# Decay rows in a matmul of their own, and up-chunks grouped with their own down-projection

**Profile.** One profiled execution on the slowest core, in us unless ns is written; L12 is line 12 of the kernel. 1 busy time (PEld: TensorE's weight loads), 2 busy tenths in 40 slices (PEclk: granted clock), 3 DMA queues, 4 the chain that ended last, 5 costly groups with the idle time before them and its releaser, 6 DMA issues.

```text
span 2470.0 us, 26192 instructions
## 1 busy us (share of the span) xinstructions
PE 2326.7 (94%) x10864; PEld 1877.8 (76%) x10864; DVE 1138.1 (46%) x1777; ACT 872.4 (35%) x1346; POOL 362.9 (15%) x319
## 2 busy tenths in 40 slices
PE   7778999999988989999999889999999999999998
PEld 6446888888856668888887757888878788878777
DVE  4873434434224545333345465555233346555443
ACT  4643412223123643222233265553322234233242
POOL 1300201112100002011031301333001111000021
PEclk9699999999999999999999999999999999999999
DMA  3202233232251002232345205224344333333231
GB/s 121 102 1 84 87 102 94 94 99 94 86 170 59 1 18 90 98 103 86 102 92 75 31 9 63 57 50 70 70 80 94 100 92 93 105 86 99 81 93 61
DMA packets 218882, 197.04 MB, mean 80 GB/s; under 512 B 5216, under 2 KB 211500, under 8 KB 218637
## 3 DMA queue, kind: packets, MB, share of 16 engines
q1 hardware_dynamic: 216748, 189.70, 29.1%
q0 software_dynamic: 1504, 5.51, 0.7%
q10 hardware_dynamic: 513, 0.17, 0.0%
HBM read 190.65 MB, written 4.72 MB: 79 GB/s over the span
## 4 chain that ended last, share of the span: by engine, by line
PE 81%; DVE 10%; ACT 6%; DMA 2%; issue 1%; POOL 0%; SPq 0%; POOLq 0%; ACTq 0%; DVEq 0%
PE bank L519 23%; PE bank L521 23%; PE bank L520 22%; PE bank L2088 4%; PE bank L2274 2%; ACT nsa_room L810 1%; DVE weight_lo L505 1%; PE bank L693 1%; PE bank L846 1%; DVE nsa_room L798 1%; DVE dsa_latents L1159 1%; DVE small L1157 1%; DVE nsa_room L822 1%; ACT dsa_softmax L810 1%; PE bank L1025 1%
## 5 line engine op out<-in xcount | busy, mean ns | idle before, releaser
L519 PE MATMUL bank<-h_hi,weight_hi 128*128 128x512 f32 (+1 forms) x1576 | 623.7, 396 | 22.8 <-DVE weight_lo L505 16.2
L521 PE MATMUL bank<-h_hi,weight_lo 128*128 128x512 f32 (+1 forms) x1576 | 618.9, 393 | 0.0
L520 PE MATMUL bank<-h_lo,weight_hi 128*128 128x512 f32 (+1 forms) x1576 | 618.7, 393 | 0.0
L505 DVE TENSOR_TENSOR weight_lo<-weight_raw,weight_hi 128x2048 fp32r<-128x2048 f32 (+2 forms) x183 | 387.1, 2116 | 402.0 <-ACT weight_hi L496 402.0
L496 ACT ACTIVATE weight_hi<-weight_raw 128x2048 fp32r<-128x2048 f32 (+2 forms) x183 | 321.4, 1756 | 372.3 <-PE bank L521 331.7
L519 PEld LDWEIGHTS bank<-h_hi,weight_hi 128*128 128x128 f32 (+1 forms) x1576 | 299.2, 190 | 89.0 <-issue 17.8
L521 PEld LDWEIGHTS bank<-h_hi,weight_lo 128*128 128x128 f32 (+1 forms) x1576 | 298.7, 190 | 64.6
L520 PEld LDWEIGHTS bank<-h_lo,weight_hi 128*128 128x128 f32 (+1 forms) x1576 | 299.4, 190 | 61.9
L519 PE MATMUL bank<-hidden_hi,weight_hi 128*128 128x512 f32 x512 | 201.8, 394 | 0.0
L521 PE MATMUL bank<-hidden_hi,weight_lo 128*128 128x512 f32 x512 | 200.7, 392 | 0.0
L520 PE MATMUL bank<-hidden_lo,weight_hi 128*128 128x512 f32 x512 | 198.7, 388 | 0.0
(11 more groups left out here) (408 smaller groups left out, 3191.4 us busy)
## 6 DMA issues: line engine op xcount, KB each, us to landing
weight_raw<-in_w_down SPq DMA_DIRECT2D x40, 1024.0 KB, 5.1
weight_raw<-in_w_up SPq DMA_DIRECT2D x32, 1024.0 KB, 5.4
weight_raw<-in_w_up SPq DMA_DIRECT2D x44, 512.0 KB, 5.1
weight_raw<-in_w_in SPq DMA_DIRECT2D x20, 1024.0 KB, 8.9
weight_raw<-in_w_in SPq DMA_DIRECT2D x26, 512.0 KB, 7.0
weight_raw<-in_w_kv_shared SPq DMA_DIRECT2D x6, 1024.0 KB, 4.9
weight_raw<-in_w_branch SPq DMA_DIRECT2D x6, 1024.0 KB, 5.0
weight_raw<-in_a_w_o SPq DMA_DIRECT2D x4, 1024.0 KB, 5.3
```

The lines of the kernel that those rows point to most:

```text
L505: dve.e.tensor_tensor(split_flat(v, 1), raw_flat(v), f32(split_flat(v, 0)), ALU.subtract).then_inc(*split.mark(("unit", v)))
L519: pe.e.matmul(o, w[0], x[0], start=start, stop=False)
L520: pe.e.matmul(o, w[0], x[1], start=False, stop=False)
L521: return pe.e.matmul(o, w[1], x[0], start=False, stop=stop)
```

**Timings so far.**

| what | value |
|---|---|
| time, median of 3 runs | 2471.87 us (2471.85 to 2475.63) |
| time of the profiled execution, its span | 2471.87 us, 2470.0 us |
| busy: PE, PEld, DVE, ACT, POOL | 94%, 76%, 46%, 35%, 15% |
| share of the chain that ended last: PE, DVE, ACT, DMA, issue | 81%, 10%, 6%, 2%, 1% |
| granted PE clock, mean | 0.972 |

**Reference program.**

```python
def forgetting_attention(q, k, v, f_logit, b_f, q_gain, k_gain):      # 8 heads of 64
    q = rmsnorm_2(q, q_gain).transpose(0, 2, 1, 3)
    k = rmsnorm_2(k, k_gain).transpose(0, 2, 1, 3)
    ...
    cum_f = jnp.cumsum(log_f, axis=1).transpose(0, 2, 1)
    ...
        s = jnp.einsum('bhqd,bhkd->bhqk', q[:, :, start:end], k[:, :, :end]) * scale
        s = s + cum_f[:, :, start:end, None] - cum_f[:, :, None, :end]
    ...
# in hybrid_layer, with D_FF_2 = 2816 (22 chunks of 128):
    u = causal_dwconv(rmsnorm_2(x, g_ffn) @ w_up, ffn_conv_w)
    u_gate, u_val = jnp.split(u, 2, axis=-1)
    x = x + (jax.nn.silu(u_gate) * u_val) @ w_down
```

**Modification.** In the attention, a tile of logits becomes two matmuls that add into one bank: the head's 64 rows, then 40 decay rows. The right-hand decay rows of a head are made by DVE at the head of its turn, in one of two buffers; POOL's part, the arrays for odd heads and the second instruction of the head scaling are gone, and PE waits for the last head scaling before the first logits. `final_factor` moves to another buffer. In the feed-forward stage the shift by one is gone: chunks 0 to 7, down, 8 to 15, down, 16 to 21, down; the weights are loaded in that order.

```diff
-def ffn_ups(s):
-    first, width = ffn_groups()[s]
-    return range(first + (s > 0), min(first + width + 1, FF2_CHUNKS))
...
     for s, (first, width) in enumerate(ffn_groups()):
-        for c in ffn_ups(s):
+        for c in range(first, first + width):
...
-                for rows in (slice(0, 64), slice(64, P)):
-                    dst = fox_head(t) if rows.start == 0 else (odd_q if t < 4 else odd_k)[:, t % 4, :]
-                    dve.e.scalar_tensor_tensor(dst[rows], fox_head(t)[rows], column("fox_q_gain_2" if t < 4 else "fox_k_gain_2")[rows],
-                                               banks.of("fox_factor", t)[rows], ALU.mult, ALU.mult
-                                               ).then_inc(*mix.dve.mark(("fox_scaled", t)))
+                dve.e.scalar_tensor_tensor(fox_head(t), fox_head(t), column("fox_q_gain_2" if t < 4 else "fox_k_gain_2"),
+                                           banks.of("fox_factor", t), ALU.mult, ALU.mult).then_inc(*mix.dve.mark(("fox_scaled", t)))
...
-        final_factor = fd
+        per_head = [fd, fe]
+        final_factor = y_sc[:, 0, :]
 
         def fox_tensor(pe):
+            pe.wait_ge(*mix.dve.when("fox_scaled", 7))
             for h in range(FOX_HEADS + 2):
...
-                    q, k = (odd_q, odd_k) if h % 2 else (fq, fk)
-                    pe.wait_ge(*fox.pool.when("rows", h))
+                    half = 64 * (h % 2)
+                    pe.wait_ge(*fox.dve.when("row", h))
 
                     def tile(i, bank):
                         S = (i + 1) * P
-                        return pe.e.matmul(bank, q[:, h // 2, i * P:S], k[:, h // 2, 0:S], start=True, stop=True)
+                        pe.e.matmul(bank, fq[half:half + 64, h // 2, i * P:S], fk[half:half + 64, h // 2, 0:S], start=True,
+                                    stop=False)
+                        return pe.e.matmul(bank, fu[half:half + 40, i * P:S], per_head[h % 2][half:half + 40, 0:S], start=False,
+                                           stop=True)
...
                 if h < FOX_HEADS:
+                    if h > 1:
+                        dve.wait_ge(*fox.pe.when("logits", h - 2, NT - 1))
+                    dve.e.tensor_scalar(per_head[h % 2], fl, const[:, C_FOXSEL + h:C_FOXSEL + h + 1], None, ALU.mult
+                                        ).then_inc(*fox.dve.mark(("row", h)))
                     for i in range(NT):
                         att_fox.vector_max(dve, h, i, causal_tile(i))
...
-        def fox_pool(pool):
-
-            pool.wait_ge(*mix.dve.when("left"))
-            pool.wait_ge(*mix.dve.when("right"))
-            for h in range(FOX_HEADS):
-                t, rows = h // 2, slice(0, 64) if h % 2 else slice(64, P)
-                q, k = (odd_q, odd_k) if h % 2 else (fq, fk)
-                pool.wait_ge(*mix.dve.when("fox_scaled", t))
-                pool.wait_ge(*(fox.pool.last() if h else mix.pool.when("fox_wide", 7)))
-                pool.e.tensor_copy(q[rows, t, :], fu[rows]).then_inc(*fox.pool.mark())
-                pool.wait_ge(*mix.dve.when("fox_scaled", 4 + t))
-                pool.wait_ge(*fox.pool.last())
-                pool.e.tensor_scalar(k[rows, t, :], fl[rows], const[rows, C_FOXSEL + h:C_FOXSEL + h + 1], None, ALU.mult
-                                     ).then_inc(*fox.pool.mark(("rows", h)))
...
-                    g = c // NC
-                    if g > 1:
-                        act.wait_ge(*tile_full.when("ffn_down", g - 2, NC - 1))
-                    act.e.activation(ffn_hidden[g % 2][0][:, c % NC, :], conv_bufs[(2 * c + 1) % 6], ACT.Copy
+                    if s > 1:
+                        act.wait_ge(*tile_full.when("ffn_down", s - 2, NC - 1))
+                    act.e.activation(ffn_hidden[s % 2][0][:, c - first, :], conv_bufs[(2 * c + 1) % 6], ACT.Copy
                                      ).then_inc(*ffn.act.mark(("hidden", c)))
...
-                        elif c > ffn_ups(s)[0]:
+                        elif c > first:
                             gather(c - 1)
...
-                gather(ffn_ups(s)[-1])
+                gather(first + width - 1)
```

More of the change, by code:

```diff
@@ L1694, in build_program @@
         fv = step(4 * T, NT, T)
-        odd_q, odd_k = y_sc, step(28 * T, 4, T)
         fl, fe, fu, fd = (step((8 + n) * T, T) for n in range(4))
@@ L2474, in dn_pool @@
             pool.wait_ge(*fox.act.when("fox_out", FOX_HEADS - 1))
-            pool.wait_ge(*fox.pool.when("rows", FOX_HEADS - 1))
             for dst, name in ((a_log, "dn_a_log_2"), (dt_bias, "dn_dt_bias_2")):
@@ L2915, in pool_program @@
             mix_pool(pool)
-            fox_pool(pool)
             dn_pool(pool)
```

**Outcome.** Slower: a run takes 2.5% more time than it did.

| | before | after |
|---|---|---|
| time, median | 2473.36 us | 2535.18 us (2530.89 to 2539.95) |
| ratio, 95% interval | 1 | 1.0253 (1.024 to 1.0267) |
| span of the profiled execution | 2470.0 us | 2534.0 us |
| granted PE clock, mean | 0.972 | 0.961 |

The kernel is 62 us slower. The profiled executions differ by 64 us. Laid beside each other at the same instructions, they part in three stretches: 5.8 us are lost ahead of the attention heads, where the change does nothing; 41.1 us from there to the product of head 6 with the values (the first of the last two heads' products); 16.9 us from the first up-chunk to the last hidden chunk of the third group. The delta-rule, merge and output stages in between and behind add less than half a microsecond.

A forecast was written before the change was run, and what follows sets the result against it. The prediction took the attention heads as bound by an ACT-DVE loop that PE's logits would enter, the first two heads by PE. Sum: 2471.9 + 26 (six heads) + 6 (first two) + 13 (group ends) = 2517 us, range 2500 to 2529.

The forecast's parts named there:

- Main cause: Attention heads: logits, hidden before, come into the loop behind DVE's last work for the previous head; 4.3 us more per head.
- A head at the full clock: Attention loop: 6.05 us from DVE's last work to the last maximum, against 1.75 before, in a 6.95 us head.
- Six heads: Attention heads in the ACT-DVE loop: 4.3 us more for each of six heads, 26 us.
- The first two heads: Start of the attention heads, paced by PE: a start about 1.5 us later and 2 x 2.16 us, 6 us.
- Group ends: Feed-forward, two group ends without the covering up-chunk: 4 us wait and 2.5 us slow matmuls each, 13 us.

**Why the prediction was right in direction and too small.**

The kernel was predicted at 2517 us, 2500 to 2529, and took 2535.18 (before 2473.36). The direction was right, and so was where the loss would arise; two terms were sized too small (26 us for what measured 34.4, and 13 for 16.9), and the range left no room for what untouched stages do.

**Main cause, right.** The prediction said that a head's logits, ready ahead of DVE before, would come into the loop between DVE's last work for one head and its maxima for the next. That is the main cause of the slowdown: the attention part alone cost 40 us (2517.0 against 2477.03), and moving only the decay row on DVE, one head ahead and under ACT's exponentials, took 32 us of the 40 away, with every doubled matmul still in place (2484.85 us). What stays, 8 us, lies in the doubled matmuls, 1.0 us a head now that PE's own work sets the pace (7.97 us against 6.95), and in the first two heads.

**A head at the full clock, right.** Predicted was 6.95 + 4.3 = 11.25 us; the heads with a full clock in their logits took 11.09. Its parts were off by a little, both ways: four maxima that find their logits ready take 1.63 us in the trace of before and not 1.75, the decay row takes 0.41 and not 0.6, and the last maximum starts 0.03 us behind the logits and not 0.2. The logit matmul over 64 rows takes 0.86 us for 512 columns, that over 40 rows 0.87; the four over 40 rows together take 2.17 us, as the four over 128 rows did before (2.16). Fewer rows save no time. The Trainium skill, "TensorE: Matmul & The Clock Gate", section "Why this matters for your kernels", says that a matmul with few contraction rows takes as long as a full one; the trace agrees, with these 0.86 and 0.87 us.

**Six heads, the first mis-sized term.** The prediction priced all six heads behind the first two at the full clock, 26 us; that PE would idle in each of them and lose its clock was left out. They cost 34.4 (76.06 us from the exponentials of head 1 to those of head 7, against 41.63 before). Three of the six had logits wholly or partly at 1.2 GHz instead of 2.4 and took 12.66, 14.72 and 15.41 us; over six heads at 11.09 that is 9.5 us more. The same wait that put the logits into the loop left PE idle for 0.9 to 3.9 us in each head, 12.3 us in the six, and the granted clock of a head's stretch was 0.67 to 0.89, where it had been 1.00 before. The two longest gaps, 3.9 and 3.1 us, stand ahead of the two heads whose logits ran almost wholly at the half clock, one of 1.8 us ahead of the head where part of them did, and 0.9 to 1.4 us ahead of the other three; what decides it from head to head was not tested.

That the wait brings the clock down is shown from both sides. With the kernel before, its single matmuls kept and only that wait added, four tiles of logits went from 2.41 to 4.06 us and the kernel lost 21 us; with the row one head ahead PE had no gap and the clock stayed at 1.00. The Trainium skill, same page, section "HAM oscillation — how this bites in real kernels", tells of a matmul loop whose wait for data, back in every iteration, brought the clock down in every iteration; the trace with the single matmuls held back agrees, with 4.06 us of logits in head after head, and that of the changed kernel in part, as three of its six heads had their logits at the full clock.

**The first two heads, right.** 6 us predicted, 6.65 measured (the exponentials of head 1 come 12.41 us later than before, of which 5.76 were lost ahead of the attention).

**Group ends, the second mis-sized term.** At two group ends no extra up-chunk covers the last hidden chunk's way through DVE, ACT and POOL any more, and PE waits for it. The prediction took 4 us of wait and 2.5 us of slow matmuls at each, 13 us, read from the third group's end. The feed-forward stage took 16.9 us longer, and its part alone cost 15.6 us. The second end waits 3.8 us, as forecast; the first waits 8.8. There DVE is behind PE, which the third group did not show. DVE in the kernel after, where it takes the product of the last up-chunk out of its bank (L2732), in the first group and then in the second:

```profile
2159.39 0.68 DVE L2732 TENSOR_TENSOR ffn_room<-bank,norm_scratch 128x512 f32<-128x512 f32 x1
...
2301.19 0.69 DVE L2732 TENSOR_TENSOR ffn_room<-bank,norm_scratch 128x512 f32<-128x512 f32 x1 [0.67 <-PE bank L515]
```

In the second group DVE waits for PE's product before it takes it. In the first it comes to the product straight from other work: PE began its 8.8 us of idling at 2159.8, behind 21 down-projection matmuls of about 0.23 us, so the up-chunk was done near 2155.0 and DVE took it 4.4 us late. Before, the extra up-chunk of 10.9 us covered this lag as well. The traces show where the lag begins: at the start of the stage, where DVE waits 2.7 us for ACT's factor of the norm before it takes the first product. From there on none of the group's products makes DVE wait for PE, before or after the change; a chunk takes DVE 10.71 us, with its waits for ACT, and PE 10.88, so the lag hardly shrinks in eight chunks. That an earlier factor would take it away was not tried.

**Not foreseen: the rest.** 5.8 of the 64 us by which the profiled executions differ were lost ahead of the attention, in stages that the change does not touch, all of them before 914 us. Kernels with the same code there differ as well: at that point the profiled execution of the attention part alone was 4.7 us late, and that of the attention part with the row one head ahead less than 0.5. The two parts alone add up to 2.26% against 2.53% for both, with overlapping intervals, so nothing shows that the change causes this. Executions of the changed kernel differ among themselves by more, 2530.89 to 2539.95 us, so it may be no more than that; what causes it was not settled. A range that ended 12 us above its sum left no room for it.

**What to carry to other kernels.**

The place of a small producer in an engine's order can count more than its length: here a row of 0.41 us cost 32 us because it stood behind the last work of the turn instead of under another engine's. Before pricing work that comes into a loop, ask whether PE will now idle in every turn, and price its matmuls at either clock. When a cover of one chunk goes away, read for each group how far the following engines lag there, and do not take one group's end for all.

**What was not expected of the hardware.**

A recurring PE wait of about 3 us was enough to run the logits at the half clock in head after head (4.06 instead of 2.41 us), though a head took only 10.2 us; with twice the matmuls behind a wait of the same kind, of 0.9 to 3.9 us, the logits ran at the half clock in three heads of six, wholly or in part, and at the full clock in the others (11.1 to 15.4 us a head).
